# Second half of each weight block's low part: from VectorE to GpSimd

**Profiler page.** The page is one execution under the profiler, slowest core; times in us unless marked ns, Lnnn a source line. Parts: engine busy times, 40 slices in busy tenths (PEclk is TensorE's granted clock), DMA queues, the critical chain, the costliest instruction groups (busy, mean ns, idle before and its releaser), DMA issues.

```text
span 1467.7 us, 28619 instructions
## 1 busy us (share of the span) xinstructions
PE 1170.3 (80%) x12166; PEld 881.2 (60%) x12166; DVE 555.5 (38%) x1313; ACT 332.0 (23%) x640; POOL 4.7 (0%) x29
## 2 busy tenths in 40 slices
PE   4999999999999998877676767676767676767673
PEld 4999888998999985454344434443444344434441
DVE  3775545887769764221211121112111211121111
ACT  2555444356563431100000000000000000000001
POOL 1000000000000000000000000000000000000000
PEclk9999999999999989998889888988898889888987
DMA  5555323434448878999999999999999999999993
GB/s 130 164 183 175 122 81 101 126 115 144 134 154 286 288 293 359 425 427 429 429 429 429 428 428 429 428 428 428 429 428 428 427 429 429 429 428 428 429 429 154
DMA packets 109218, 471.85 MB, mean 321 GB/s; under 512 B 12940, under 2 KB 82788, under 8 KB 85476
## 3 DMA queue, kind: packets, MB, share of 16 engines
q1 hardware_dynamic: 106320, 470.50, 80.0%
q10 hardware_dynamic: 2836, 0.45, 0.2%
HBM read 469.88 MB, written 1.05 MB: 321 GB/s over the span
## 4 chain that ended last, share of the span: by engine, by line
DMA 46%; PE 45%; DVE 4%; issue 2%; ACT 1%; SPq 1%; DVEq 0%; ACTq 0%
DMA ybuf<-in_w_up 29%; DMA ring<-in_w_up 16%; PE bank L857 9%; PE acc L658 8%; PE acc L659 8%; PE acc L660 8%; PE bank L834 2%; PE bank L878 2%; DVE ring_parts L1208 1%; PE acc L888 1%; DMA dsk<-in_ssd_d 1%; PE bank L651 1%; PE acc L651 1%; PE bank L727 1%; PE bank L767 1%
## 5 line engine op out<-in xcount | busy, mean ns | idle before, releaser
L1611 DVE SCALAR_TENSOR_TENSOR tmpu<-acc,bank 128x128 f32<-128x128 f32 x63 | 18.1, 288 | 654.5 <-ACT acc L1134 654.4
L658 PE MATMUL acc<-hbuf_parts,ring_parts 128*128 128x256 f32 x704 | 204.4, 290 | 0.0
L659 PE MATMUL acc<-hbuf_parts,ring_parts 128*128 128x256 f32 x704 | 200.1, 284 | 0.0
L660 PE MATMUL acc<-hbuf_parts,ring_parts 128*128 128x256 f32 x704 | 199.9, 284 | 0.0
L857 PE MATMUL bank<-ybuf,acc 128*32 128x256 f32 x1344 | 196.7, 454 | 0.0
L1208 DVE TENSOR_TENSOR ring_parts<-ring,ring_parts 128x1024 fp32r<-128x1024 f32 x136 | 160.4, 1221 | 70.3 <-ACT ring_parts L987 70.3
L987 ACT ACTIVATE ring_parts<-ring 128x1024 fp32r<-128x1024 f32 x136 | 135.8, 1047 | 31.9 <-DMA ring<-in_w_branch 24.6
L857 PE MATMUL bank<-ring,acc 128*32 128x256 f32 x1344 | 97.7, 450 | 56.1 <-DMA ring<-in_w_up 42.1
L1132 ACT ACTIVATE cbm<-bank 128x256 f32<-128x256 f32 x63 | 24.1, 383 | 509.9 <-PE bank L857 509.9
L658 PEld LDWEIGHTS acc<-hbuf_parts,ring_parts 128*128 128x128 f32 x704 | 135.9, 193 | 4.6 <-issue 4.5
L659 PEld LDWEIGHTS acc<-hbuf_parts,ring_parts 128*128 128x128 f32 x704 | 135.9, 193 | 0.0
(11 more groups left out here) (342 smaller groups left out, 1703.1 us busy)
## 6 DMA issues: line engine op xcount, KB each, us to landing
ybuf<-in_w_up SPq DMA_DIRECT2D x41, 2048.0 KB, 38.0
ring<-in_w_in SPq DMA_DIRECT2D x52, 1024.0 KB, 5.2
ring<-in_w_gate SPq DMA_DIRECT2D x21, 2048.0 KB, 33.7
ring<-in_w_up SPq DMA_DIRECT2D x21, 2048.0 KB, 38.1
mbuf<-in_w_down SPq DMA_DIRECT2D x21, 2048.0 KB, 36.2
ring<-in_w_down SPq DMA_DIRECT2D x21, 2048.0 KB, 36.6
hbuf<-in_w_gate SPq DMA_DIRECT2D x20, 2048.0 KB, 33.6
ybuf<-in_w_down SPq DMA_DIRECT2D x20, 2048.0 KB, 36.5
```

Of the source, the lines that this page charges most:

```text
L658: pe.matmul(to, ah, bh, start=start, stop=False)
L659: pe.matmul(to, ah, bl, start=False, stop=False)
L660: return pe.matmul(to, al, bh, start=False, stop=stop)
L1611: dve.scalar_tensor_tensor(gt1[:, j, :, :], tht[:, j, :, :], 1.0, tr[:, :, 0:64], ALU.add, ALU.mult)\
```

**Starting point.**

| | us |
|---|---|
| median of 3 runs (lowest, highest) | 1469.56 (1468.37, 1473.41) |
| the profiled execution's own time | 1469.86 |
| its span | 1467.7 |
| TensorE busy | 1170.3 |
| VectorE busy | 555.5 |
| ScalarE busy | 332.0 |
| GpSimd busy | 4.7 |
| low parts on VectorE (136 halves, 1221 ns each) | 160.4 |
| high parts on ScalarE (136 halves, 1047 ns each) | 135.8 |

**Task.**

```python
def _hybrid_mixer(h, w_in, ..., w_branch, w_out):
    (a_q, a_k, a_v, a_f, s_z, s_xbc, s_dt, m_q, m_k, m_v, m_i, m_f, m_o, g_raw) = [
        h @ w for w in jnp.split(w_in, SPLIT_POINTS, axis=-1)]
    y_att = _forgetting_attention(a_q, a_k, a_v, a_f + att_f_bias)
    y_ssd = _ssd_mixer(...)
    y_ml = _mlstm_mixer(...)
    gates = jax.nn.sigmoid(g_raw + gate_bias)
    u = (gates[..., 0, :] * (y_att @ w_branch[0]) + gates[..., 1, :] * (y_ssd @ w_branch[1])
         + gates[..., 2, :] * (y_ml @ w_branch[2]))
    return u @ w_out
# then x = x + mixer(rmsnorm(x)); x = x + moe(rmsnorm(x)); rmsnorm(x)
# moe: (silu(xb @ w_gate[e]) * (xb @ w_up[e])) @ w_down[e] for the experts chosen
```

**Patch.** The low part of the second half of every block is made by a loop on GpSimd, which waits for the second high half and counts on a semaphore of its own; VectorE makes the first half only. TensorE waits for each half on that half's semaphore.

```diff
-        blk_lo = sem("blk_lo")
+        blk_lo = [sem(f"blk_lo{i}") for i in range(2)]
...
+            for n in range(NB):
+                pool.wait_ge(blk_hi, 2 * n + 2)
+                if n:
+                    pool.wait_ge(blk_lo[1], n)
+                c = slice(KC // 2, KC)
+                pool.tensor_tensor(ring_parts[:, n % RING, 0, c, :], ring[:, n % RING, 0, c, :],
+                                   ring_parts[:, n % RING, 1, c, :].bitcast(F32), ALU.subtract).then_inc(blk_lo[1], 1)
...
                     if c % 4 == 0:
-                        pe.wait_ge(blk_lo, 2 * n + c // 4 + 1)
+                        pe.wait_ge(blk_lo[c // 4], n + 1)
...
             def block_low(n):
-                for i, c in enumerate((slice(0, KC // 2), slice(KC // 2, KC))):
-                    dve.wait_ge(blk_hi, 2 * n + i + 1)
-                    dve.tensor_tensor(ring_parts[:, n % RING, 0, c, :], ring[:, n % RING, 0, c, :],
-                                      ring_parts[:, n % RING, 1, c, :].bitcast(F32), ALU.subtract).then_inc(blk_lo, 1)
+                dve.wait_ge(blk_hi, 2 * n + 1)
+                c = slice(0, KC // 2)
+                dve.tensor_tensor(ring_parts[:, n % RING, 0, c, :], ring[:, n % RING, 0, c, :],
+                                  ring_parts[:, n % RING, 1, c, :].bitcast(F32), ALU.subtract).then_inc(blk_lo[0], 1)
```

**Estimate beforehand.** The prediction took TensorE to bound the kernel where the change acts and the DMA engines behind 700 us. Its terms, 1.1 + about 1.0 + 0.4, or 2.5 us, off 1469.6 gave 1467.1 us, between 1463.0 and 1472.5.

**After the run.** About level: a run takes 0.37% more time than it did.

| | before | after |
|---|---|---|
| median of 11 runs, us | 1469.98 | 1475.81 |
| lowest, highest, us | 1467.85, 1473.41 | 1471.3, 1476.91 |
| profiled execution's span, us | 1467.7 | 1474.4 |
| VectorE busy, us | 555.5 | 528.7 |
| GpSimd busy, us | 4.7 | 180.1 |

The ratio is 1.0037, with a 95% interval of 1.0027 to 1.0047: slower by 0.37%, or 5.4 us of 1470 (the medians lie 5.8 us apart).

A forecast was written before the change was run, and what follows sets the result against it.

The forecast's parts named there:

- What bounds the kernel: From 440 to 520 us TensorE, busy 78.60 of 80 us; behind 700 us the DMA engines, 98% busy.
- What VectorE's relief is worth: One pass of 1.18 us per block leaves VectorE; shorter waits of TensorE bring 2.5 us, carried through to the expert stage.
- a residual that VectorE takes up too late: TensorE stands 1.2 us for the residual taken up at 517.59; with one pass gone it comes 1.14 us sooner.
- ScalarE's squares: TensorE's wait of 1.2 us for these hangs on VectorE's outputs and may shrink too, by about 1.0 us.
- the reciprocals: A few tenths of a microsecond go here as well, counted as 0.4 us.
- GpSimd's own pass: The second half's low part, estimated at 2.4 us on GpSimd, fits the room before TensorE wants it.
- 3.4 us of room behind the high half: From ScalarE's end of the high half at 505.02 to TensorE's need of the second half at 508.46.
- nearly all of that is idle time moved: Of the 80 us of work taken off VectorE, nearly all saves no time, as TensorE hardly waits for VectorE.
- The prediction's rival: Memory contention makes GpSimd need 4 us or more; about ten blocks open 0.6 us late: 1475.6 us; slower by over 0.3%: 0.12.

**Why the prediction was wrong.**

Forecast was a kernel 2.5 us faster. It became 0.37% slower (1475.8 us against 1470.0) because operations of VectorE with two SBUF inputs, and one copy within SBUF, stand while GpSimd's pass runs; with GpSimd's passes made and nobody waiting for them the kernel took 1474.2 us, without them 1467.7.

- *What bounds the kernel.* The prediction had TensorE as the limit up to the router and the DMA engines behind it. That held: up to the output stage the changed kernel is late by what TensorE waits for VectorE and by the lower clock behind the longest of these waits, and behind 700 us the DMA engines are 98% busy as before.
- *What VectorE's relief is worth.* It forecast 2.5 us from shorter waits: 1.1 for a residual that VectorE takes up too late, 1.0 for ScalarE's squares, 0.4 at the reciprocals. For the relief alone the size came out near, in part by luck: with no second half made by anybody the kernel took 1467.7 us, 0.21% under the one before (0.12% to 0.30%). The wait of 1.2 us for the residual disappeared there, as forecast; the one for the squares stayed 1.2 us, so that term was wrong. No wait names a reciprocal; the waits for low parts, 0.5 us before, disappeared. That makes 1.7 us, and the traced span was 1.6 shorter.
- *GpSimd's own pass.* The forecast gave it 3.4 us of room behind the high half. Alone it takes 2.4 to 2.5 us, 2.58 in the mean, and TensorE had no wait for it. By the Trainium skill (GPSIMD Engine Reference, 3.1 Elementwise) the estimate was 2.4 us; the trace agrees.
- *The step that failed.* The sum treated 80 us of VectorE's work as removed ("nearly all of that is idle time moved"), let every other operation keep its length and so put the price of GpSimd's pass on VectorE at nothing. Of the 72.9 us of busy time that the passes' leaving was worth, 46.1 came back as standing: it went from 555.5 to 528.7 us, and is 482.6 without GpSimd's passes. A silu of 418 ns took 1454, a branch sum of 425 took 980, a copy of 0.42 us took 2.63. In the first 52 of the 68 blocks VectorE has idle time enough: with unread passes TensorE was 0.04 us behind the kernel without them there, and with GpSimd used for these blocks alone the kernel took 1468.8 us, no more than before. In the branch stage, where VectorE also normalises and sums, the delay grew to 2.4 us, and around the output projection by 5.4 more.
- *The other side.* The prediction's rival had the two engines hold each other up and priced it at 1475.6 us, near the time that was measured, but through a late second half: GpSimd needing 4 us or more, and about ten blocks opening late. That the engines hold each other up was right; the path was not, and the nearness of the number is luck: GpSimd was not late for TensorE anywhere; VectorE was. With VectorE making both halves of the last 4 blocks again the kernel took 1471.8 us.

The Trainium skill (SBUF — State Buffer, Who interferes with whom) says that "A DVE instruction with two SBUF inputs contends with a GpSimd instruction that reads SBUF", and that whichever comes first keeps the pair of memory ports that both share for the whole instruction. The trace agrees: a sum begun at 507.96 us ended at 510.14, 0.27 us behind GpSimd's pass, while a step with one input in PSUM took its 0.41 us inside the same pass; and a GpSimd pass that met a running pass of VectorE took 3.08 us.

In the traced executions the changed kernel is 5.55 us behind at 539 us and 6.7 at the end, though GpSimd does nothing in the expert stage. This is not the change's: from the last load ahead of that stage (540.1 us in the kernel before) to the end, the traces took 927.6 us before, 928.7 in the changed kernel, 928.8 without the passes and 927.5 with unread passes. Why that stage varies by 1.3 us stays open.

**What to carry to other kernels.**

Work moved from VectorE to GpSimd is priced twice: its time on GpSimd, and the time that VectorE's two-input operations within SBUF stand beside it; look in the stage where VectorE's outputs release the limiting engine. Offload only where VectorE has idle time (here 52 of 68 blocks, with no loss and no gain clear of the noise: 1468.8 us, ratio 0.9985 to 1.0003) and keep the stages where it has none. Where it must overlap, issue GpSimd's pass in short pieces: four of 256 columns instead of one of 1024 brought the kernel from 1.0037 to 1.0008 of the time before, though GpSimd was then busy 215.6 us instead of 175.4 for it. No form of the move was clearly faster than leaving the work on VectorE.

**What the runs showed of the hardware.**

The longer stand of TensorE for the residual cost more than its length. The busy time and the granted clock around the output projection (stretch, length, TensorE busy, clock, DMA share, GB/s), in the changed kernel, where TensorE had stood 2.0 us for the residual:

```profile
515.00:520.00 5.00, 4.83 (x40) 1.00 0.61 201
520.00:525.00 5.00, 3.02 (x17) 0.73 1.03 430
```

With VectorE making both halves of the last 4 blocks, where it had stood 1.2 us for the same residual:

```profile
515.00:520.00 5.00, 3.79 (x32) 1.00 0.91 311
520.00:525.00 5.00, 5.00 (x44) 1.00 1.04 410
```

In the first, TensorE ran at the lower level of its clock, 1.2 GHz, behind the stand, and its instructions followed each other every 0.21 us from 522.70 to 525.62 instead of every 0.12: about 14 of them, 1.3 us lost. In the second the clock stayed at 2.4 GHz. With unread passes the stand was 2.3 us and the granted clock 0.66 from 520 to 525 us.

The copy from SBUF to SBUF, which has a single input, also stood behind GpSimd's pass: 2.63 us against 0.42, and 0.96 with the pass in pieces.
